# Splitting the partitions of the Fourier transfers, and moving their stores to GpSimd's queue, in an encoder layer on eight cores

### Which function is being tuned?

```python
DEPTH = 1; x_prompt (16, 2048, 1024), x_sample (2, 8192, 1024), 16 meta tokens in front of every sequence
def fourier_mix(u):
    B, L = u.shape[0], u.shape[1]                       # L = 2064 or 8208
    ug = u.astype(jnp.float32).reshape(B, L, N_FOURIER_GROUPS, FOURIER_GROUP_WIDTH)      # 4 groups of 128
    f = jnp.fft.fft2(ug, axes=(1, 3), norm="ortho").real
    return f.reshape(B, L, FOURIER_WIDTH).astype(u.dtype)

def mixer_block(h, pos, norm_g, w_in, b_gate, sink, w_attn_out, w_fourier, w_out):
    z = rms_norm(h, norm_g) @ w_in
    q, k, v, u, g = jnp.split(z, SPLITS, axis=-1)
    ...
    a = window_attention(q, k, v, sink) @ w_attn_out    # window 128, 8 query heads, 2 key heads, rope
    f = fourier_mix(u) @ w_fourier
    gates = jax.nn.sigmoid((g + b_gate).astype(jnp.float32)).astype(h.dtype)
    merged = gates[..., :D_MODEL] * a + gates[..., D_MODEL:] * f
    return merged @ w_out

h = h + mixer_block(h, ...)
h = h + jnp.square(jax.nn.relu(rms_norm(h, norm_mlp_g) @ w_mlp_up)) @ w_mlp_down       # d_ff 4096
y = rms_norm(h, norm_final_g)[:, N_META:]
```

### What does the change do?

- The transfers of 86 partitions (prompt u) are issued as two, 0 to 80 and 80 to 86; those of 76 partitions (sample y) as 0 to 64 and 64 to 76; the stores of 124 partitions to `fT_scr` as 0 to 112 and 112 to 124. The loads of u_s (108 partitions) and the stores of y (110 and 88 partitions) stay whole.
- All stores of the Fourier part (y, frame, C outputs) move from SyncE's queue to GpSimd's, in a new function `store_behind`, after the rope additions of the same tile.
- The sample's transform has five u buffers of its own instead of two shared ones, in the space of its y buffers; the first prompt's has four, in the space of the C output buffers `souts`. Its loads therefore wait for the last stores out of `souts`.
- The first prompt's steps are placed from tile i_m + 2 on, instead of i_m, and its first loads of u are issued behind tile i_m instead of i_m - 1.

```diff
--- before.py
+++ after.py
@@ -275,12 +275,14 @@
     souts = [nc.alloc_sbuf_tensor_at("sout%d" % k, [128, 512], BF16, offset=F0.base + 1024 * k) for k in range(8)]
     TB_s = W0.alloc([128, KA_S, 2, 2, 2, NBO_S], BF16)
+    yb_off = W0.cur
     Yb_s = [W0.alloc([128, 2 * KC_S, 512], BF16) for _ in range(2)]
     assert W0.cur <= W1.base
-    ucs = [nc.alloc_sbuf_tensor_at("uc%d" % k, [128, 4, 512], BF16, offset=F0.base + 8192 + 4096 * k) for k in range(2)]
-
-    ucs_1 = [nc.alloc_sbuf_tensor_at("ux%d" % k, [128, 4, 512], BF16, offset=x_off + 4096 * k) for k in range(4)] + ucs
+    ucs_p = [nc.alloc_sbuf_tensor_at("up%d" % k, [128, 4, 512], BF16, offset=F0.base + 4096 * k) for k in range(4)]
+    ucs_s = [nc.alloc_sbuf_tensor_at("us%d" % k, [128, 4, 512], BF16, offset=yb_off + 4096 * k) for k in range(5)]
+
+    ucs_1 = [nc.alloc_sbuf_tensor_at("ux%d" % k, [128, 4, 512], BF16, offset=x_off + 4096 * k) for k in range(4)] + ucs_p[2:4]
     Yb_1 = Yb_p + [nc.alloc_sbuf_tensor_at("yx%d" % k, [128, KC_P, 512], BF16, offset=x_off + 8192 * k) for k in range(2)]
     wut = F0.alloc([128, 4, D], F32)
@@ -319,7 +321,7 @@
     S_xo, S_vo, S_ko, S_qo = slots("xnT_out", 3), slots("v_out", 3), slots("k_out", 2), slots("q_out", 2)
     S_tab, S_tabz, S_vset, S_tb = slots("tab", 2), sig("tabz"), sig("vset"), slots("tb", 2)
     S_g1, S_g1s, S_kp, S_kc = sig("g1_in", 16), sig("g1s"), sig("kp"), sig("kc")
-    S_uc, S_ya, S_ybs, S_ybp = slots("uc_in", 2), slots("ya_out", 3), slots("ybs_in", 2), slots("ybp_in", 2)
+    S_ucs, S_ucp, S_ya, S_ybs, S_ybp = slots("ucs_in", 5), slots("ucp_in", 4), slots("ya_out", 3), slots("ybs_in", 2), slots("ybp_in", 2)
     S_uc1, S_yb1 = slots("uc1_in", 6), slots("yb1_in", 4)
     S_fo, S_so = slots("f_out", 2), slots("so_out", 8)
...
             self.tag, self.sq, self.na, self.nb, self.nbo, self.fa, self.tb = tag, sq, na, nb, nbo, fa, tb
-            self.ucs, self.S_uc, self.c0, self.yb, self.S_yb = ucs, S_uc, c0, yb, S_yb
...
@@ -411,17 +413,24 @@
         def last(self, kind):
             return max(m for m, s in enumerate(self.steps) if s[0] == kind)
-    FS = Fourier("fs", 2, NA_S, NB_S, NBO_S, KC_S, fa_s, TB_s, ucs, S_uc, 0, Yb_s, S_ybs, u_s, y_s, 0)
-    FP = [Fourier("fp0", 0, NA_P, NB_P, NBO_P, KC_P, fa_p, TB_p, ucs, S_uc, NB_S // 4, Yb_p, S_ybp, u_p[0], y_p[0],
+
+    PARTS_86, PARTS_124 = [(0, 80), (80, 86)], [(0, 112), (112, 124)]
+    FS = Fourier("fs", 2, NA_S, NB_S, NBO_S, KC_S, fa_s, TB_s, ucs_s, S_ucs, [(0, NA_S)], Yb_s, S_ybs, u_s, y_s, 0)
+    FP = [Fourier("fp0", 0, NA_P, NB_P, NBO_P, KC_P, fa_p, TB_p, ucs_p, S_ucp, PARTS_86, Yb_p, S_ybp, u_p[0], y_p[0],
                   NB_S // 4),
-          Fourier("fp1", 1, NA_P, NB_P, NBO_P, KC_P, fa_p, TB_p, ucs_1, S_uc1, 0, Yb_1, S_yb1, u_p[1], y_p[1],
+          Fourier("fp1", 1, NA_P, NB_P, NBO_P, KC_P, fa_p, TB_p, ucs_1, S_uc1, PARTS_86, Yb_1, S_yb1, u_p[1], y_p[1],
                   NB_S // 4 + NB_P // 4)]
+
+    so_after, so_now = [], [0] * 8
+    for k in range(20):
+        so_now[k % 8] += 16 * (2 if k // 4 == 3 else 1)
+        so_after.append(so_now[k % 8])
     order_f = [FS, FP[0], FP[1]]
     place = {}
     i_m = ends[0] + 7
-    for (F, i0, i1) in ((FS, ends[2] + 4, i_m), (FP[0], i_m, N + 2)):
+    for (F, i0, i1) in ((FS, ends[2] + 4, i_m), (FP[0], i_m + 2, N + 2)):
         where = [(i, q) for i in range(i0, i1) for q in range(4)]
         slots_f = []
         for m, s in enumerate(F.steps):
@@ -471,7 +480,7 @@
                 if F is FP[0]:
                     filled(e, FS.key(FS.last("C")))
                 elif F is FP[1]:
-                    e.wait_ge(S_fo[0].sem, 16 * 5)
+                    e.wait_ge(S_fo[0].sem, 16 * 6)
             k0, n, rows = F.cuts[j], F.cuts[j + 1] - F.cuts[j], 128 if g < 4 else 4
             tile_, row, at = (frame, 4 * FW, g * FW) if g < 4 else (fsp, FW, 0)
             if j == 0:
@@ -486,7 +495,7 @@
         else:
             k = F.number[("C", j, g)] - F.number[("C", 0, 0)]
             if k >= 8:
-                stored(e, S_so, k - 8)
+                e.wait_ge(S_so[k % 8].sem, so_after[k - 8])
             rows = 128 if j < 4 else 4
             dst, src = souts[k % 8][0:rows, :], b.tile[0:rows, :]
         e.wait_ge(b.full, u + 1)
@@ -565,9 +574,9 @@
                 kind, j, g = F.steps[m]
                 b = take(e, ring, F.key(m))
                 if kind == "A":
-                    k, n_ = F.c0 + j // 4, len(F.ucs)
+                    k, n_, np_ = j // 4, len(F.ucs), len(F.parts)
                     if j % 4 == 0:
-                        e.wait_ge(F.S_uc[k % n_].sem, F.S_uc[k % n_].after(k // n_))
+                        e.wait_ge(F.S_uc[k % n_].sem, F.S_uc[k % n_].after(k // n_ * np_ + np_ - 1))
                     e.matmul(b.tile[0:2 * F.ka, :], lhsT=F.fa[0:F.na, 0:2 * F.ka], rhs=F.ucs[k % n_][0:F.na, j % 4, :],
                              start=True, stop=True).then_inc(b.full, 1)
                 elif kind == "B":
@@ -578,7 +587,7 @@
                     yb, s_ = F.yb[j % n_], F.S_yb[j % n_]
                     if g == 0:
-                        e.wait_ge(s_.sem, s_.after(j // n_ if F.long else j // n_ * 2 + 1))
+                        e.wait_ge(s_.sem, s_.after(j // n_ * 2 + 1))
                     k0, n, rows = F.cuts[j], F.cuts[j + 1] - F.cuts[j], 128 if g < 4 else 4
                     c0, kind_ = (g * 128, g // 2) if g < 4 else (508, 0)
                     for i in range(n):
@@ -654,20 +663,23 @@
                                     ).then_inc(S_tab[k % 2].sem, 16)
             def load_u(F, j):
-                k, n_ = F.c0 + j, len(F.ucs)
-                e.dma_start(out=F.ucs[k % n_][0:F.na, :, :].rearrange("p b c -> p (b c)"),
-                            in_=F.u_src.rearrange("(na nb) c -> na (nb c)", nb=F.nb)[:, j * 2048:(j + 1) * 2048]
-                            ).then_inc(F.S_uc[k % n_].sem, 16)
+                n_ = len(F.ucs)
+                for (p0, p1) in F.parts:
+                    e.dma_start(out=F.ucs[j % n_][p0:p1, :, :].rearrange("p b c -> p (b c)"),
+                                in_=F.u_src.rearrange("(na nb) c -> na (nb c)", nb=F.nb)[p0:p1, j * 2048:(j + 1) * 2048]
+                                ).then_inc(F.S_uc[j % n_].sem, 16)
             def load_y(F, j):
                 k0, n = F.cuts[j], F.cuts[j + 1] - F.cuts[j]
                 yb, s_ = F.yb[j % len(F.yb)], F.S_yb[j % len(F.yb)]
-                if F.long:
-                    e.dma_start(out=yb[0:F.nb, 0:2 * n, :], in_=F.y_scr[2 * k0:2 * (k0 + n), :, :].rearrange("m b c -> b m c")
-                                ).then_inc(s_.sem, 16)
-                else:
-                    for ri in range(2):
+                for ri in range(2):
+                    if F.long:
+                        p0, p1 = ((0, 64), (64, F.nb))[ri]
+                        e.dma_start(out=yb[p0:p1, 0:2 * n, :],
+                                    in_=F.y_scr[2 * k0:2 * (k0 + n), p0:p1, :].rearrange("m b c -> b m c")
+                                    ).then_inc(s_.sem, 16)
+                    else:
                         e.dma_start(out=yb[ri * F.nb:(ri + 1) * F.nb, 0:n, :],
                                     in_=F.y_scr.rearrange("(k r) b c -> r b k c", r=2)[ri, :, k0:k0 + n, :]
                                     ).then_inc(s_.sem, 16)
@@ -679,7 +691,9 @@
                 if F is FS:
                     e.wait_ge(S_wf.sem, V_WF)
                 elif F is FP[0]:
-                    filled(e, FS.key(FS.last("A")))
+
+                    for k in range(12, 20):
+                        e.wait_ge(S_so[k % 8].sem, so_after[k])
                 else:
                     e.wait_ge(S_xn.sem, S_xn.after(N - 1))
@@ -687,7 +701,7 @@
                 for j in range(len(F.ucs)):
                     load_u(F, j)
-            def around(F, m):
+            def loads_behind(F, m):
                 kind, j, g = F.steps[m]
                 if kind == "A" and j % 4 == 3:
@@ -695,36 +709,15 @@
                     if c + len(F.ucs) < F.nc:
                         filled(e, F.key(m))
                         load_u(F, c + len(F.ucs))
-                    evacuated(e, F, m)
-                    k = F.y0 + c
-                    e.dma_start(out=F.y_scr[:, 4 * c:4 * c + 4, :].rearrange("m b c -> m (b c)"),
-                                in_=yas[k % 3][0:2 * F.ka, :, :].rearrange("m b c -> m (b c)")).then_inc(S_ya[k % 3].sem, 16)
                     if c == F.nc - 1:
                         for d in range(3):
-                            stored(e, S_ya, k - d)
-                        if F is FP[0]:
-
-                            for d in range(8):
-                                stored(e, S_so, 19 - d)
+                            k = F.y0 + c - d
+                            e.wait_ge(S_ya[k % 3].sem, S_ya[k % 3].after(k // 3))
                         for q in range(len(F.yb)):
                             load_y(F, q)
-                elif kind == "B":
```

(58 more changed lines are left out.)

### Where does the old version spend its time?

How to read it: one execution, slowest core, us unless ns; L and a number is a source line. 1 busy time by engine, 2 the same in 40 slices (tenths; PEclk the granted TensorE clock), 3 DMA queues, 4 the chain that set the end, 5 groups by cost and what they waited for, 6 DMA issues and landing times.

```text
span 3222.0 us, 49422 instructions; the slowest of 8 cores (3190.7 to 3222.0 us)
## 1 busy us (share of the span) xinstructions
PE 2755.4 (86%) x16357; PEld 1368.3 (42%) x16357; DVE 1347.7 (42%) x1906; ACT 1071.6 (33%) x2097; POOL 576.3 (18%) x665
## 2 busy tenths in 40 slices
PE   5866766645279999999999999989999999999998
PEld 4633444433124444444444444444444444444443
DVE  3655542423244345362434525334352534535242
ACT  3556533322224133241313324132341413324131
POOL 2531222223041011110101212011120101112000
PEclk9999887877569999999999999999999999999999
DMA  7688765555396333424243342434335233442523
GB/s 190 182 240 227 237 214 144 150 138 163 101 170 155 124 130 128 146 93 159 88 137 113 129 157 86 135 113 137 124 112 176 72 118 131 131 143 92 165 73 123
DMA packets 166594, 455.14 MB, mean 141 GB/s; under 512 B 34101, under 2 KB 60941, under 8 KB 165587
## 3 DMA queue, kind: packets, MB, share of 16 engines
q1 hardware_dynamic: 151423, 399.15, 38.4%
q0 software_dynamic: 14928, 52.84, 8.5%
HBM read 400.03 MB, written 96.72 MB: 154 GB/s over the span
## 4 chain that ended last, share of the span: by engine, by line
PE 67%; issue 2%; DVE 2%; POOL 1%; ACT 1%; DMA 0%; DVEq 0%; POOLq 0%; SPq 0%; ACTq 0%
PE ps L1324 21%; PE ps L1310 18%; PE ps L1266 10%; PE ps L1291 5%; PE ps L1250 3%; PE ps L1280 3%; PE ps L1275 3%; PE ps L1223 2%; PE ps L1196 2%; DVE sb L1509 1%; PE ps L1216 1%; PE ps L1232 1%; POOL mT L1614 0%; ACT L1445 0%; DMA sb<-V_scr 0%
## 5 line engine op out<-in xcount | busy, mean ns | idle before, releaser
L1324 PE MATMUL ps<-sb,sb 128*128 128x512 bf16 x3072 | 666.9, 379 | 0.9 <-ACT sb L1486 0.6
L1310 PE MATMUL ps<-sb,sb 128*128 128x512 bf16 x2688 | 623.4, 387 | 0.0
L1324 PEld LDWEIGHTS ps<-sb,sb 128*128 128x128 bf16 x3072 | 299.7, 98 | 366.2 <-issue 6.5
L1310 PEld LDWEIGHTS ps<-sb,sb 128*128 128x128 bf16 x2688 | 266.0, 100 | 328.4 <-issue 27.2
L1516 DVE TENSOR_TENSOR sb<-ps,sb 128x512 f32<-128x512 f32 x192 | 132.4, 690 | 644.1 <-PE ps L1324 567.4
L1567 DVE TENSOR_TENSOR sb<-sb 128x512 bf16<-128x512 f32 x384 | 258.3, 701 | 286.9 <-ACT sb L1486 284.1
L1486 ACT ACTIVATE sb<-ps 128x512 f32<-128x512 f32 x384 | 225.4, 598 | 423.5 <-PE ps L1310 400.7
L1266 PE MATMUL ps<-sb,sb 128*128 128x512 bf16 x1536 | 349.2, 381 | 0.0
L1587 POOL TENSOR_TENSOR sb<-sb,sb 128x512 bf16<-128x512 bf16 x184 | 210.5, 1164 | 748.3 <-ACT sb L1436 748.3
L1614 POOL TENSOR_TENSOR mT<-sb,sb 128x512 bf16<-128x512 f32 x96 | 121.2, 1263 | 1104.8 <-DVE sb L1550 1104.8
L1424 ACT ACTIVATE xn<-sb 128x1024 bf16<-128x1024 f32 x48 | 50.1, 1045 | 636.0 <-DVE sb L1516 636.0
(11 more groups left out here) (121 smaller groups left out, 2728.6 us busy)
## 6 DMA issues: line engine op xcount, KB each, us to landing
sb<-wup_bf SPq DMA_DIRECT2D x192, 512.0 KB, 3.3
sb<-wdn_bf SPq DMA_DIRECT2D x192, 512.0 KB, 3.7
sb<-xsr SPq DMA_DIRECT2D x81, 512.0 KB, 6.8
sb<-xp SPq DMA_DIRECT2D x64, 512.0 KB, 8.0
yp<-sb SPq DMA_DIRECT2D x32, 512.0 KB, 3.3
xnT_scr<-sb SPq DMA_DIRECT2D x48, 256.0 KB, 6.1
sb<-xnT_scr SPq DMA_DIRECT2D x12, 1024.0 KB, 12.4
y_s<-sb SPq DMA_DIRECT2D x19, 440.0 KB
```

The costliest lines, as they stand in the source:

```text
L1310: ins = e.matmul(b.tile[:, :], lhsT=wups[j % 3][:, kt, (f % 2) * 128:(f % 2 + 1) * 128], rhs=xnT[st % 2][:, :, kt, :], start=(kt == 0), st ...
L1324: ins = e.matmul(b.tile[:, :], lhsT=actT[:, i * 4 + f, t * 128:(t + 1) * 128], rhs=wdns[j % 4][:, f, :], start=(i == 0 and f == 0), stop=( ...
```

### What were the times without the change?

| | before |
|---|---|
| median of 3 runs | 3222.17 us (3218.94 to 3224.39) |
| profiled execution | 3223.53 us, span of its slowest core 3222.0 us |
| spans of the 8 cores | 3190.7 to 3222.0 us, mean granted clock 0.934 to 0.939 |
| TensorE (PE) busy | 2755.4 us, 86% |
| VectorE (DVE), ScalarE (ACT), GpSimd (POOL) busy | 1347.7, 1071.6, 576.3 us |
| queue issued by SyncE | 399.15 MB, 38.4% of 16 DMA engines' span |
| queue issued by GpSimd | 52.84 MB, 8.5% |

### Did it help?

New time over old: 0.9719, so faster.

The changed kernel takes 3134.19 us (median; before, on the same chip, 3223.28 us). The ratio is 0.9719 with a 95% interval of 0.9700 to 0.9739: 2.8% or some 90 us faster, where 132 us were forecast and 3062 us to 3130 us was the range. The profiled execution took 3132.95 us, with cores from 3114.5 to 3131.4 us. I compare core 0 throughout (3222.0 us before, 3126.3 us after). On the other seven every stage lies within 9 us of core 0's, in every kernel, but for the first prompt's transform before the change: 156.9 us on core 0, 144.2 to 154.9 us on the others.

What follows compares the result with a forecast made beforehand. In the first 884 us TensorE was taken to wait for transfers; 42 + 40 + 12 + 46 = 140 us off the critical path, less 8 us for Pool, gave 3090 us, range 3062 to 3130.

Steps and rivals of the forecast that it cites:

- 22 us of the tail to the stores' new queue: Second prompt: first u lands some 18 us earlier with fT stores on Pool's queue; those stores' end gives 4 us.
- A split makes these loads fast: First prompt's u: 86 partitions take 6.8 us for 344 KB, read as few of 16 DMA engines; 80 partitions apart helps.
- forecast 40: Sample's y loads: 76 partitions split at 64 give back 40 of the 51.3 us TensorE waits for y_s.
- GpSimd's stores cost 8 us: Pool's queue: 8 us taken off the gain because its stores now wait in order among its rotations.
- Five u buffers give 12 us in the sample's step A: Sample: five u buffers instead of two give back 12 of the 24.7 us TensorE waits for u_s.
- The first prompt's waits give 42 us: First prompt's transform: split u loads and four buffers filled two tiles earlier give 42 of about 51 us back.
- The tail gives 46 us: Second prompt, from 783 us: earlier first u 18 us, faster product groups about 24 us, fT stores 4 us.
- 24 forecast: Second prompt: six groups of products follow at 1.90 us each instead of 6.8, about 24 us less in all.
- 4 forecast: Second prompt's end: the fT stores, 869.8 to 884 us with 7.27 us of issuing, give 4 us.
- The second stage does not change: After the first 884 us: the remaining 2,330 us are TensorE's own and do not change.

### Why was the prediction right in its direction and wrong in its size?

**The main cause.** The kernel got faster because the transfers of 86, 76 and 124 partitions were split. With the splits alone in the kernel before it took 3110.6 to 3112.2 us (ratio 0.9648, 0.9625 to 0.9670), against 0.9719 (0.9700 to 0.9739) for the whole change; with everything of the change except the splits it took 3253.2 and 3255.2 us, some 30 us more than before. So the splits gave about 114 us and the moved stores, buffers and later start took about 22 us back. The prediction booked 12 us to five u buffers, 22 us of the tail to the stores' new queue, and part of 42 us to four buffers and a later start; with the splits alone, the first prompt's stretch and the tail became as short as in the changed kernel.

**A split makes these loads fast: right.** The prediction read from one row of the old trace that a u load of 86 partitions and 344 KB took 6.8 us, about 52 GB/s, and inferred few DMA engines. The windows of the tail show it. In the kernel before, only u loads of 86 partitions ran from 813 to 819 us, and from 790 to 796 us only the last of the `fT_scr` stores, which I take to be the one of 124 partitions. With the splits alone, only u loads, now of 80 and 6 partitions, ran from 718 to 722 us (window, length, busy us of PE, PEld, DVE, ACT, POOL, then PEclk, DMA share, GB/s; two lines of before, one with the splits):

```profile
790.00:796.00 6.00, 0.00 (x0) 0.00 (x0) 0.00 (x0) 0.00 (x0) 0.00 (x0) 0.50 0.24 72
...
813.00:819.00 6.00, 1.70 (x4) 0.43 (x3) 1.37 (x2) 1.18 (x2) 0.00 (x0) 0.50 0.13 52
```

```profile
718.00:722.00 4.00, 1.53 (x4) 0.87 (x5) 0.38 (x1) 0.59 (x1) 0.00 (x0) 0.50 0.98 258
```

A share of 0.13 of 16 engines is 2.1 engines, 0.24 is 3.8 and 0.98 is 15.7. The Trainium skill ("DMA: Bandwidth & Descriptors", the section on why a DMA increments its semaphore by 16) states that a transfer is spread over the largest number of engines up to 16 that divides the outermost dimension on both of its sides: by that rule 86 partitions use 2, 76 and 124 use 4, and 80, 64 and 112 use 16. The trace agrees for 86 (2.1), for 124 (3.8) and for 80 (15.7).

The sample's step B fell from 121.0 to 77.6 us (43 us, forecast 40) and returned to 119.7 us when the transfers were made whole again in the changed kernel. Of the 43 us, 33.6 are waits for y_s (51.3 to 17.7 us). Another 8 us come from the clock, which the sum did not have: the same products kept TensorE busy for 71.86 us at a granted clock of 0.73 before and for 63.81 us at 0.87 after. So that the 40 us came out so nearly is in part luck.

**GpSimd's stores cost 8 us: wrong, the step that failed.** The prediction charged 8 us for stores that wait in order among GpSimd's rotations, and looked for the harm in the rotations; it did not ask who waits for the moved stores themselves. The sample's step A became 15.4 us longer (100.9 to 116.3 us), because TensorE now waited 33.2 us for ScalarE, which waited 41.7 us for stores of y to leave three staging buffers. GpSimd's program puts them behind the store of u and the two rotations of an earlier tile: the first went out 8.2 us after its last copy, against 0.1 us when SyncE issued it, and all 19 went out 6.5 us late in the mean, against 0.8 us. With the y stores alone put back on SyncE step A took 85.4 us and the kernel 3102.7 to 3112.3 us. With them still on GpSimd, but its program in TensorE's order, they went out 1.4 us late in the mean, step A took 83.4 us and the kernel 3095.0 to 3111.8 us, although a store took 7.9 us to land instead of 7.2. So the order in GpSimd's program is the cause, not its queue. A fourth staging buffer hid the same lateness (90.1 us). The same order made step C 4.8 us longer (27.7 to 32.5 us, and 27.4 us after the reordering). In the kernel's time it cost about 27 to 30 us (ratio 0.9719 against 0.9636 with the y stores on SyncE and 0.9627 after the reordering), where 8 us had been charged. These repaired kernels cannot be told from the one with the splits alone (0.9648) by their times: their intervals overlap.

**Five u buffers give 12 us in the sample's step A: right in mechanism, hidden by the stores.** All 24.7 us of waits for u_s went, but none of it showed while the stores were late. Once they are in time, the five buffers are worth more than forecast: 85.4 us with the y stores on SyncE, against 105.1 us with two u buffers and the splits alone, some 20 us (16 us in the mean of the eight cores).

**The first prompt's waits give 42 us: the split right, the rest nothing, and too large.** The waits for u fell from about 51 us to 2.8 us, but the stretch from the sample's end to this transform's end only from 156.9 to 125.7 us, 31 us (28 us in the mean of the eight cores). With the splits alone it is 126.4 us though 26.9 us of waits for u remain: four buffers and the start two tiles later bring nothing there. Part of what took their place can be seen in the changed kernel: TensorE waited 19.6 us for ScalarE in this stretch, and ScalarE 18.2 us for x. SyncE issued no load of x from 584.32 us until 616.37 us, since it stood before the first u loads, for the last stores out of `souts` among others (9.5 us); the next load of x went out behind eight of u, and ScalarE and then TensorE stood for it:

```profile
584.32 0.39 SPq L652 DMA_DIRECT2D sb<-xp  x1
...
613.38 2.89 SPq L668 DMA_DIRECT2D up<-u_p  x8
...
616.37 0.35 SPq L652 DMA_DIRECT2D sb<-xp  x1
...
631.20 1.06 ACT L773 ACTIVATE sb<-sb 128x1024 bf16<-128x1024 f32 x1 [9.31 <-DMA sb<-xp]
...
633.32 0.62 PE L580 MATMUL ps<-up,sb 86*88 86x512 bf16 x1 [8.85 <-ACT sb L826]
```

What bounds the stretch at about 125 us was not tried and stays open.

**The tail gives 46 us: nearly right in size, not in its parts.** It fell from 101.4 to 59.1 us, 42 us. The prediction gave 18 us of this to moving the `fT_scr` stores out of the way of the u loads. TensorE's wait for the first u did fall from 23.4 to 4.2 us, but the splits alone bring it to 12.2 us, and the moved stores without the splits to about 12 us. The six groups of products took 21 us less (24 forecast), the end of the tail nothing less (4 forecast): from the last product to the second stage it takes 15 us in both. And the tail with the splits alone is 56.3 us, shorter than the changed one. GpSimd issues its six `fT_scr` stores (4.15 us) before the first y store, so the copies wait later:

```profile
732.09 4.15 POOL L1038 DMA_DIRECT2D fT_scr<-sb  x6
...
747.12 3.16 ACT L826 ACTIVATE sb<-ps 88x512 bf16<-88x512 f32 x6 [7.84 <-DMA y_p<-sb]
```

and from the first of the last stores to the second stage it takes 13.4 us on GpSimd (774.89 to 788.29) against 8.8 us on SyncE with the splits (755.79 to 764.55).

**Sum on core 0.** Forecast +12 +40 +42 +46 -8 = 132 us. Measured: step A with its gap to B -17.2, step B +43.4, the gap from B to C +0.6, step C -4.8, first prompt +31.2, tail +42.3, which is 95.5 of the 95.7 us. Of the 36 us that are missing, 21 us are in step A (+12 -8 forecast, -17.2 measured) and 5 us in step C, both from the late stores; 11 us are in the first prompt and 4 us in the tail, and step B gives 3 us more than forecast. **The second stage does not change: right**, 2338.0 us in both.

### What carries over to other kernels?

Look at a transfer's partition count before its queue: splitting 86 into 80 and 6, 76 into 64 and 12, and 124 into 112 and 12 was worth 114 us of 3222 us, and nothing else in the change was needed for it. When a transfer is moved to another engine, read that engine's program order around it and ask who waits for its landing; the order of GpSimd's program cost 33 us of step A (116.3 against 83.4 us), while on SyncE's queue step A was no shorter (85.4 us) than on GpSimd's in the better order. A wait that vanishes from TensorE's list (24.7 us for u_s) is a gain only if no other takes its place, so read the list again with the staging buffers' owners in it.

### What was not expected of the hardware?

Moving stores to a second queue gained no time here. The Trainium skill ("Perfetto Trace Analysis", DMA Optimizations) suggests that it may make sense, especially with loops or control flow, to give loads to one DMA-capable engine and stores to another. This case does not bear it out: the kernel before with the splits alone, all of its Fourier loads and stores on one queue, was some 22 us faster than the changed one, and even in TensorE's order GpSimd's stores of y gave a step A of 83.4 us against 85.4 us with them on SyncE, hardly a difference.

With the waits gone TensorE was granted a higher clock: 0.73 before and 0.87 after in step B, 0.88 and 0.94 in step A of the kernel before and of the reordered one. In step B this gave back 8 us of busy time beyond the waits (71.86 to 63.81 us for the same products). Step A with GpSimd's program reordered ran the DMA engines at a share of 0.96 and 308 GB/s, and the y stores then took up to 11.7 us to land, while TensorE waited only 9.9 us for ScalarE in it, where it had waited 33.2 us.
